# Layer 1's mixer gate, prepared wholly inside layer 0's down-projection

## What was changed

Each of the first four down-projection tiles of layer 0 is followed by the additions of two weight tiles of part 8, the last four by none; the loads keep step. The row sum stands between output tiles 4 and 5 on TensorE, the turn behind tile 5, and the copy and the bias on VectorE behind the residuals of tiles 4 and 5. Layer 1's mixer loses these steps. On TensorE, tiles 4 to 7 of layer 0's down-projection are written out where a loop stood.

```diff
+ADA_DOWN = [[(8, t * 2 + a) for a in range(2)] if t < 4 else [] for t in range(8)]
...
 # SyncE, the loads of the down-projection
                     if L + 1 < DEPTH:
-                        load_ada(8, i)
+                        for p, k in ADA_DOWN[i]:
+                            load_ada(p, k)
...
 # TensorE, layer L's mixer
-                if L:
-                    sum_rows(L * 6 + 2, L * TURNS + 1)
-                else:
+                if L == 0:
                     for k in range(4):
                         ada_block(L * 6 + 2, k)
                 win_block(L, 2)
...
                 pe.wait_ge(tr_ready, L * 4 + 3)
-                ada_turn(L * TURNS + 1, bank=7)
+                if L == 0:
+                    ada_turn(L * TURNS + 1, bank=7)
                 pe.wait_ge(tr_ready, L * 4 + 4)
...
 # TensorE, the down-projection
                 ffn_down(0, 0, True)
                 ffn_down(0, 1)
-                with pe.Fori(1, KD // 2) as i:
-                    ffn_down(i, 0)
-                    ffn_down(i, 1)
+                if L + 1 < DEPTH:
+                    with pe.Fori(1, 2) as i:
+                        ffn_down(i, 0)
+                        ffn_down(i, 1)
+                    ffn_down(2, 0)
+                    sum_rows(8, TURNS + 1)
+                    ffn_down(2, 1)
+                    turn_beside(TURNS + 1)
+                    ffn_down(3, 0)
+                    ffn_down(3, 1)
+                else:
+                    with pe.Fori(1, KD // 2) as i:
+                        ffn_down(i, 0)
+                        ffn_down(i, 1)
...
 # VectorE, layer L's mixer
                 split_lo(L, 5)
-                if L:
-                    summed_rows(L * 6 + 2)
-                else:
+                if L == 0:
                     ada_rows(L * 6 + 2)
...
-                ada_mod(L * TURNS + 1, L * 6 + 2, bank=7)
+                if L == 0:
+                    ada_mod(L * TURNS + 1, L * 6 + 2, bank=7)
...
 # VectorE, the down-projection, behind the residual of tile t
                         scaled_low((L + 1) * 16 + t + 1, t, 8)
-                        for s in range(2):
-                            add_tile(8, t, s)
+                        if t == 4:
+                            summed_rows(8)
+                        if t == 5:
+                            ada_mod(TURNS + 1, 8, bank=5)
+                        for p, k in ADA_DOWN[t]:
+                            for s in range(2):
+                                add_tile(p, k, s)
```

## What the kernel has to compute

```python
def _modulation(cond, w_ada, b_ada):
    m = jax.nn.silu(cond) @ w_ada + b_ada
    return jnp.split(m[:, None, :], 6, axis=-1)

def _layer(x, cond, lp, ctx, rope):
    sh1, sc1, g1, sh2, sc2, g2 = _modulation(cond, lp['w_ada'], lp['b_ada'])
    h = _rmsnorm(x, lp['norm1_w']) * (1 + sc1) + sh1
    u = h @ lp['w_in']
    ...
    x = x + g1 * (mix @ lp['w_out'])
    h2 = _rmsnorm(x, lp['norm2_w']) * (1 + sc2) + sh2
    a, gt = jnp.split(h2 @ lp['ffn_w1'], 2, axis=-1)
    x = x + g2 * ((jax.nn.silu(a) * gt) @ lp['ffn_w2'])
```

## Where the time went without the edit

| what | before |
|---|---|
| time, median of 3 (lowest to highest) | 1026.23 us (1026.20 to 1026.52) |
| time of the profiled execution | 1025.52 us |
| its span | 1023.6 us |
| TensorE busy (granted clock) | 992.7 us, 97% (0.996) |
| VectorE busy | 729.3 us, 71% |
| ScalarE busy | 449.3 us, 44% |
| gate additions on VectorE, L1439 | 70, mean 1342 ns |
| row sums on TensorE, L564 | 80, median 379 ns |

### One profiled run, no edit

One profiled execution on the slowest core, in us unless ns is written; L12 is line 12 of the kernel. 1 busy time (PEld: TensorE's weight loads), 2 busy tenths in 40 slices (PEclk: granted clock), 3 DMA queues, 4 the chain that ended last, 5 costly groups with the idle time before them and its releaser, 6 DMA issues.

```text
span 1023.6 us, 15786 instructions
## 1 busy us (share of the span) xinstructions
PE 992.7 (97%) x6264; PEld 913.7 (89%) x6264; DVE 729.3 (71%) x1243; ACT 449.3 (44%) x730; POOL 102.0 (10%) x99
## 2 busy tenths in 40 slices
PE   8999999999999999999999999999999999999995
PEld 4798894789999999999999889567999999999995
DVE  5697878878888879657678887896888555553333
ACT  3466556455333333343335665544643333333321
POOL 0003333003000000000001332300200000000100
PEclk9999999999999999999999999999999999999998
DMA  9842246225554555354442234541544333323331
GB/s 383 353 182 97 89 160 233 106 84 219 187 207 162 201 203 187 107 186 169 159 166 84 72 123 166 172 166 42 206 165 164 124 124 123 123 85 119 136 113 62
DMA packets 30681, 158.79 MB, mean 155 GB/s; under 512 B 3424, under 2 KB 4384, under 8 KB 20128
## 3 DMA queue, kind: packets, MB, share of 16 engines
q1 hardware_dynamic: 28896, 145.96, 39.4%
q10 hardware_dynamic: 1728, 12.06, 2.8%
HBM read 155.48 MB, written 2.52 MB: 154 GB/s over the span
## 4 chain that ended last, share of the span: by engine, by line
PE 86%; DVE 6%; ACT 3%; DMA 3%; issue 1%; POOL 0%; SPq 0%; DVEq 0%; POOLq 0%; ACTq 0%
PE ps L518 25%; PE ps L520 25%; PE ps L519 25%; DMA adas<-wada_dram 3%; DVE wlo L1412 1%; PE ps L547 1%; PE ps L605 1%; ACT whi L1088 1%; PE ps L981 1%; PE ps L960 1%; PE ps L779 1%; PE ps L859 1%; PE ps L969 0%; PE ps L564 0%; PE ps L806 0%
## 5 line engine op out<-in xcount | busy, mean ns | idle before, releaser
L518 PE MATMUL ps<-h_hi,whi 128*128 128x386 f32 (+1 forms) x1104 | 379.3, 344 | 3.2 <-DVE wlo L1412 2.1
L520 PE MATMUL ps<-h_hi,wlo 128*128 128x386 f32 (+1 forms) x1104 | 374.8, 339 | 0.0
L519 PE MATMUL ps<-h_lo,whi 128*128 128x386 f32 (+1 forms) x1104 | 373.3, 338 | 0.0
L1412 DVE TENSOR_TENSOR wlo<-stage,whi 128x2048 fp32r<-128x2048 f32 (+2 forms) x106 | 219.5, 2071 | 104.0 <-ACT whi L1088 103.0
L1088 ACT ACTIVATE whi<-stage 128x2048 fp32r<-128x2048 f32 (+2 forms) x106 | 184.3, 1738 | 210.4 <-PE ps L520 210.1
L518 PEld LDWEIGHTS ps<-h_hi,whi 128*128 128x128 f32 x1104 | 208.5, 189 | 10.3 <-issue 8.6
L519 PEld LDWEIGHTS ps<-h_lo,whi 128*128 128x128 f32 x1104 | 208.7, 189 | 0.3
L520 PEld LDWEIGHTS ps<-h_hi,wlo 128*128 128x128 f32 x1104 | 207.5, 188 | 0.0
L518 PE MATMUL ps<-hid_hi,whi 128*128 128x384 f32 x352 | 118.4, 336 | 0.0
L520 PE MATMUL ps<-hid_hi,wlo 128*128 128x384 f32 x352 | 118.3, 336 | 0.0
L519 PE MATMUL ps<-hid_lo,whi 128*128 128x384 f32 x352 | 118.3, 336 | 0.0
(11 more groups left out here) (304 smaller groups left out, 1157.0 us busy)
## 6 DMA issues: line engine op xcount, KB each, us to landing
stage<-wf_dram SPq DMA_DIRECT2D x44, 1024.0 KB, 4.8
adas<-wada_dram SPq DMA_DIRECT2D x80, 512.0 KB, 5.8
stage<-wf_dram SPq DMA_DIRECT2D x32, 704.0 KB, 4.1
stage<-win_dram SPq DMA_DIRECT2D x18, 1024.0 KB, 4.8
stage<-wout_dram SPq DMA_DIRECT2D x8, 1024.0 KB, 6.0
adaf<-wada_dram ACTq DMA_DIRECT2D x6, 1024.0 KB, 15.3
small<-small_dram SPq DMA_DIRECT2D x2, 1202.5 KB, 10.5
stage<-win_dram ACTq DMA_DIRECT2D x2, 1024.0 KB, 13.5
```

The lines of the kernel that those rows point to most:

```text
L518: mm(out, ah, bh, start=(k == 0), stop=False)
L519: mm(out, ah, bl, start=False, stop=False)
L520: return mm(out, al, bh, start=False, stop=(k == n - 1))
L1412: tt(wlo[:, g % 2, 0:width], stage[:, g % 2, 0:width], whi[:, g % 2, 0:width].bitcast(F32), ALU.subtract)\
```

## Forecast, written ahead of the run

TensorE, busy 97% of the span, was taken to bound the kernel, so only short waits could move. Terms +1.3 +1.3 +0.2 -1.0 -0.6 = +1.2 us gave 1027.4 us, range 1025.4 to 1028.8.

## On the chip

The kernel needs nearly the same time, 0.32% more.

| what | before | after |
|---|---|---|
| time, median (lowest to highest) | 1026.18 us (1025.49 to 1026.52, 6 runs) | 1029.63 us (1029.28 to 1030.84, 6 runs) |
| ratio to before, 95% interval | | 1.0032, 1.0020 to 1.0045 |
| span of the profiled execution | 1023.6 us | 1027.4 us |
| TensorE busy, granted clock | 992.7 us, 0.996 | 992.1 us, 0.997 |
| VectorE busy | 729.3 us | 728.6 us |

The kernel became 3.45 us slower. The forecast was 1027.4 us with a range up to 1028.8 us, so the time lies above the range. No engine had more to do, and the granted clock is the same: the time is in waits. Output tiles are counted from 0.)

The account below looks back on a forecast made before the run.

Parts of the forecast that it names:

- the split 1.3 us late: Layer 0's down-projection: a second pair of additions, estimated at 2.5 us, delays the weight split; TensorE waits 1.3 us, twice.
- the row sum swallowed by the second of these waits: Layer 0's down-projection, after tile 4: the row sum's 1.00 us fits inside TensorE's wait for the late split.
- the 465.2 that was counted: Layer 0's down-projection: when TensorE needs the next tile's split, about 1.15 us after it ends at 464.05.
- The pair after tile 2 just fits again: Layer 0's down-projection: the earlier stall moves TensorE back, so the additions after tile 2 cause no new wait.
- the turn (forecast 0.2): Layer 0's down-projection: the turn moved there costs 0.2 us.
- the return in layer 1: Layer 1: removing the row sum gives back 1.0 us, removing copy and turn 0.6 us.
- 0.6 us for copy and turn: Layer 1: TensorE's 1.20 us wait for VectorE's 0.42 us copy goes, but only 0.6 us is counted as returned.
- Tiles 4 to 7 lose additions that nothing waited for: Layer 0's down-projection, last four tiles: removing their additions gains nothing; no term in the sum.
- A way to the slower side: Second pair also takes 3.24 us, both stalls grow 0.75 us, layer 1 keeps the row sum's microsecond: 1029.9 us; slower 0.18.

Follow-up runs that it names:

- the three of the experiments: Against the kernel before: additions and loads alone moved, ratio 1.0036; the same with second pairs behind the split, 1.0000; whole change with second pairs behind the split, 1.0004.

## Review

### Why the prediction was wrong

**The main cause.** VectorE's second pair of gate additions stood ahead of its split of the next output tile's weights, without which TensorE cannot start that tile. TensorE stood still until the split was there, ahead of two of the eight output tiles, and each of these became 1.80 us longer. With the additions and their loads alone moved, the kernel was as slow as with the whole change (ratio to before 1.0036, the change 1.0032). With everything moved, but the second pair placed behind the split, it was back (1.0004, interval 0.9994 to 1.0014), and no output tile began late.

**The mechanism was forecast, its size was too small.** This is the first of two steps that failed, and 1.3 us of the 2.2 us by which the forecast missed. The forecast had the split 1.3 us late before the fourth and the sixth output tile (tiles 3 and 5, counted from 0), and the row sum swallowed by the second of these waits. All of that happened, but 1.80 us were lost each time. The rows of tile 3 show four small terms that the forecast left out. The second pair waits 0.21 us for the first one's last result. TensorE needs the split earlier than at the 465.2 that was counted: in the kernel before, the first product of that tile starts at 465.05, and of these 0.15 us the longer tile 2 took back 0.11 us, which leaves 0.04 us. TensorE's first product starts 0.14 us after the split has ended (466.45 and 466.59). The product after it follows 0.25 us later and not 0.17 us. With the 1.3 us they make 1.77 us. "The pair after tile 2 just fits again" was nearly so: the two tiles with a split that came just in time took 0.11 and 0.13 us more. With 0.24 us for the turn (forecast 0.2) the down-projection grew by 4.08 us, where 2.8 us had been forecast.

**The other step that failed is the return in layer 1, and here the mechanism was wrong.** The forecast counted 1.0 us back because the row sum's 1.00 us stood in the chain of waits, and 0.6 us for copy and turn. The traces show 0.14 and 0.25 us given back. A chain of waits names the releaser that came last, not by how much. In the kernel before, VectorE's next work in the mixer began at 566.56 us after a ScalarE instruction that lies behind the row sum in the chain. These are ScalarE's and VectorE's own rows of the kernel before just ahead of it:

```profile
565.39 1.13 ACT L1193 ACTIVATE v<-upad,small 128x388 f32<-128x388 f32 x2
```

```profile
564.21 2.29 DVE L1412 TENSOR_TENSOR wlo<-stage,whi 128x2048 fp32r<-128x2048 f32 x1
566.56 1.81 DVE L1596 SCALAR_TENSOR_TENSOR v<-upad,small,v 128x388 f32<-128x388 f32 x3
```

ScalarE ended at 566.52 and VectorE's own weight split at 566.50, so the chain went by ScalarE with almost nothing between the two. VectorE had worked without a break since 541.22, on rows that never waited for the row sum at 545.64. With the row sum gone, ScalarE comes earlier and VectorE does not. The same rows of the kernel after:

```profile
567.75 1.13 ACT L1205 ACTIVATE v<-upad,small 128x388 f32<-128x388 f32 x2
```

```profile
567.77 2.30 DVE L1424 TENSOR_TENSOR wlo<-stage,whi 128x2048 fp32r<-128x2048 f32 x1
569.97 1.15 DVE L1608 SCALAR_TENSOR_TENSOR v<-upad,small,v 128x388 f32<-128x388 f32 x2
```

ScalarE is ready at 568.88 and VectorE's split ends at 570.07; the next row starts at 569.97, straight behind the split (2.20 us after its start; in the kernel before it was 2.35 us, and the 0.14 us returned are this difference, to rounding). VectorE now sets the pace there, and 1.06 of TensorE's 1.20 us turn into waiting: 0.45 us of it show right away, at 570.21, where TensorE waits for this very split. Two kernels without late splits, which differ in the place of row sum, copy and turn (and in the loop's form), agree: one row of VectorE late in the mixer shows a return of 0.37 us for all three, one profile of each.

**"Tiles 4 to 7 lose additions that nothing waited for" was nearly right.** In all four kernels without additions behind the last output tiles (the kernel after and the three of the experiments), the first VectorE work of layer 1 that waits for TensorE came 0.23 to 0.24 us earlier than the end of the down-projection alone would put it (in the kernel after, 3.79 us late at that end and 3.55 us late behind it). The forecast had nothing there. In the kernel before, layer 1's first weight split stood behind the additions of tile 6 and ended at 522.40, and the program has TensorE wait for it ahead of its first product of layer 1:

```profile
516.24 3.24 DVE L1439 SCALAR_TENSOR_TENSOR acc<-adas,cond,acc 128x1024 f32<-128x1024 f32 x2
...
520.11 2.29 DVE L1412 TENSOR_TENSOR wlo<-stage,whi 128x2048 fp32r<-128x2048 f32 x1
```

```profile
522.08 0.34 PE L520 MATMUL ps<-hid_hi,wlo 128*128 128x384 f32 x1
522.49 0.34 PE L518 MATMUL ps<-h_hi,dthi 128*48 128x386 f32 x1
```

These two products start 0.41 us apart; in the kernels without those additions the same two start 0.18 us apart. It is the same kind of wait that cost the change its time, in small.

**The sum.** 4.08 us in the down-projection, less 0.24, 0.14 and 0.25 us, is 3.45 us, which is the difference of the medians. That it fits to the last digit is luck: the interval of the ratio reaches from 2.1 to 4.6 us. The profiled executions differ by 3.8 us instead: the kernel after entered the stage 0.29 us earlier, and later in layer 1 TensorE waited longer for loads of gate weights. Over the whole kernel that wait was 3.0 us before, 3.5 us after, and between 2.3 and 4.8 us in the three experiments, in no order that follows the changes. Whether it gives or takes something systematically stays open, with one profile of each kernel.

**Range and odds.** The forecast lay 2.2 us too low: 1.3 us too little lost in the down-projection, 1.2 us too much returned in the mixer, and 0.24 us returned that it did not count. Its range ended at 1028.8 us. A way to the slower side was named that comes to 1029.9 us, close to the 1029.63 us measured, with a chance of 0.18 for slower. Half of its reason held: the row sum's microsecond was not given back. The other half did not, since the second pair took 2.48 us and not 3.24 us; that the number came so close is in part luck.

### What to carry to other kernels

When work is moved onto an engine that is idle on average, look at what stands behind it in that engine's program order and at the slack of that: here about 1.0 us of slack behind a pair of additions (the split ended at 464.05, TensorE needed it at 465.05) took no second 2.48 us, while the same work placed behind the split filled a gap and cost nothing. Taking an instruction out of the chain of waits returns no more than the time until the next-latest releaser takes over, so read that engine's rows too before counting its time as won: the row sum took 1.00 us in the chain, and VectorE, right behind, let 0.14 us through. With a profile at hand, cut one stage at the releases of the bounding engine and compare the lengths tile by tile; averages over the span (97% busy before and after) don't show such a loss.

### What the runs showed of the hardware

Two equal pairs of additions on VectorE took 3.24 and 2.48 us in one output tile; of the four additions the first took 2.04 us, the others about 1.28 us. The longer pair begins while GpSimd runs an addition of its own, as GpSimd's timeline of the kernel after shows:

```profile
458.54 1.16 POOL L2048 TENSOR_TENSOR ny<-nv 128x384 f32<-128x384 f32 x1 [215.75 <-ACT nv L1390]
```

VectorE's first addition starts at 458.74, 0.96 us before that one ends, and the pair is 0.76 us longer than the next. It is not the place as the first pair that costs: in the kernel before, the only pair behind the last output tile, with no GpSimd instruction beside it, took 2.47 us. In the Trainium skill, the page "SBUF — State Buffer", section "Who interferes with whom", says that a VectorE instruction with two inputs in SBUF and a GpSimd instruction that reads SBUF get in each other's way; the trace agrees, with these 0.76 us. No run took the GpSimd instruction away, so this is read from the overlap alone.

A weight split that ends just before it is needed is not free: output tiles 2 and 4 in the kernel after took 11.55 and 11.57 us instead of 11.44 us, without a wait that the list of waits counts. VectorE's split for tile 2 and TensorE's products around that tile's beginning show where it goes:

```profile
451.56 1.63 DVE L1424 TENSOR_TENSOR wlo<-stage,whi 128x1408 fp32r<-128x1408 f32 x1
```

```profile
453.14 0.34 PE L522 MATMUL ps<-hid_hi,wlo 128*128 128x384 f32 x1
453.33 0.41 PE L520 MATMUL ps<-hid_hi,whi 128*128 128x384 f32 x1
453.58 0.34 PE L521 MATMUL ps<-hid_lo,whi 128*128 128x384 f32 x1
```

The split ends at 453.19, 0.12 us before TensorE would start the tile (453.31, 0.17 us behind the last product). The first product starts 0.14 us after the split's end, and the next follows after 0.25 us instead of 0.17 us. The same 0.14 to 0.15 us and 0.25 us stand at the beginnings of tiles 3, 4 and 5.
